# The counts of a threshold search, moved from behind the next unit's work to the head of their own step on ScalarE

## The chip, the core and the metric

The kernel runs on one core of one Trainium2 chip. Its engines work side by side, each through its own queue in order: TensorE (PE) multiplies matrices, VectorE (DVE), ScalarE (ACT) and GpSimd (POOL) work on elements, SyncE (SP) issues most DMAs. They wait for each other by semaphores. The metric is the device time of one execution in microseconds; lower is better.

## The reference

One inference step of one decoder layer: a prompt of 2048 tokens and 64 sampled tokens. From one normalised input come a sparse attention and a state-space mixer side by side, then an output projection and a squared-ReLU MLP of width 4096. The attention looks only at the 256 best earlier tokens of each row, chosen by an indexer:

```python
s = jnp.einsum('bqhd,bld->bqhl', qi, ki) * (IDX_DIM ** -0.5)
score = jnp.einsum('bqhl,bqh->bql', jax.nn.relu(s), wi) * (N_IDX_HEADS ** -0.5)
score = jnp.where(admissible[None], score, -jnp.inf)
_, idx = lax.top_k(score, topk)
valid = idx <= q_pos[None, :, None]
```

The attention's softmax then runs over the chosen tokens alone. Everything is float32.

## The kernel before

The prompt is cut in 16 tiles of 128 rows. For tiles 2 to 15 the kernel finds, for each row, the 256th best score bit by bit: DVE proposes a threshold (`trial`), an engine counts the scores above it over the whole width of the tile, DVE settles the bit (`turn`) and writes the next trial. The upper 19 bits of a tile are counted on ACT (`count_upper`, L1873, a Sign activation over 128 x 384 to 128 x 2048 elements with a sum), the lower 13 on DVE itself (L2242). Then DVE makes the mask (`choose`). The scores come from PE's index products (L1580), ACT's relu (L1886) and DVE's weighted accumulation (L2175, L2178).

One list, `plan`, sets the order of all engines. Each engine walks through it and does its own part of each unit:

- `("S", s, p, k)` is step k of the selection in stage s. In position p the tile p-1 of the stage is in its upper search, tile p-2 in its lower search, and tile p has its scores computed. Stage 0 has tiles 2 and 3, stages 1 to 3 have four tiles each. A tile has 20 steps and 19 counts.
- `W`, `N`, `M`, `U`, `D`, `E` are the main work on blocks of 512 tokens: output projection, transposes, norms, up and down projection, end. In each unit ACT first evicts what PE made for the unit ahead (L1811 for `U`, L1824 for `D`, two banks each), then splits float32 weights into a high half (L1768); DVE makes the low half (L2089) as soon as the high one is there. After a `U` ACT also makes the high half of the hidden values (L1840), around which POOL squares and subtracts (L1989, L1997). POOL adds the evicted partial sums (L2008).
- `A` units are the attention of four tiles, and others (`SF`, `GL`, ...) the sampled tokens.

`merge` distributes the S and A units over the main units of the three first blocks by given costs, so that the plan reads U S S U S S D S D S and the like. Stage 0 runs earlier, beside the sampled tokens. PE writes its products of main units to a ring of three banks (`RING`): it waits for an eviction before it fills a bank again.

On DVE, a step begins with the wait for the count of the step before (`count_ok`), the settling (L2185) and the next trial (L2194); then follow the lower count of the other tile, the accumulation of a score piece, and the settling of the lower bit. So trial k is written at the head of step k, and count k is wanted at the head of step k+1.

On ACT, count k of stages 1 to 3 stands behind ACT's work of the plan's next unit: `count_after` names for each S unit the unit behind which its count is issued, and `count_step` issues it. In stage 0 it stands in its own step, behind the relu.

Of the kernel before, what the change touches and what calls it, by code (L numbers as in the profile page):

```python
# [420 lines left out]
class Count:  # L421
# [9 lines left out]
    def wait(self):  # L431
        self.eng.wait_ge(self.sem, self.n)
# [350 lines left out]
def blend(nc, A, ident, par):  # L783
# [5 lines left out]
    BITS, UPPER = 32, 19  # L789
# [14 lines left out]
    SELECT = ((2, 3), (4, 5, 6, 7), (8, 9, 10, 11), (12, 13, 14, 15))  # L804
# [36 lines left out]
    def feed_units(g):  # L841
        T = nt(g)
        out = [(("W", g, 0, i), 5.4) for i in range(T)]

        at = [(2 * i, ("W", g, 1, i), 0.0) for i in range(T)] + [(2 * i + 12, ("N", g, i), 0.0) for i in range(T)]
        at += [(2 * i + 3 + k, ("M", g, i, k), 0.0) for i in range(T) for k in range(9)]
        out += [(u, c) for _, u, c in sorted(at, key=lambda x: (x[0], x[1][0] != "W", x[1][2]))]
        for j in range(NU):
            out += [(("U", g, j), 5.4)]
            if j % 2 and j >= 3:  # L850
                out += [(("D", g, j // 2 - 1, q), 2.7) for q in range(T)]
        at = [(2 * q, ("D", g, ND - 1, q), 2.7) for q in range(T)]
        at += [(min(2 * i + 3, 2 * T - 1) + k if k < 4 else max(2 * i + 7, 2 * T + i), ("E", g, i, k), 0.0) for i in range(T) for k in range(5)]
        at += [(2 * T - 2, ("F", g, T - 1), 0.0)] * (g == NG - 1)
        return out + [(u, c) for _, u, c in sorted(at, key=lambda x: (x[0], x[1][0] != "D", x[1][2]))]

    def merge(main, side):
        whole, share = sum(c for _, c in main), sum(c for _, c in side) * 1.04
        out, a, b, i = [], 0.0, 0.0, 0
        for u, c in main:  # L860
            out.append(u)
            a += c
            while i < len(side) and b + side[i][1] / 2 <= share * a / whole:
                out.append(side[i][0])
                b += side[i][1]
                i += 1
        return out + [u for u, _ in side[i:]]

    samples, first_side = sample_units(), select_units(0) + attend_units(0)
    plan = [u for u, _ in first_side[:2]] + [("SQ",)] + [u for u, _ in first_side[2:14]]  # L870
# [7 lines left out]
    place = {u: n for n, u in enumerate(plan)}  # L878
# [167 lines left out]
    with ExitStack() as ctx:  # L1046
# [197 lines left out]
        def sample_loads(eng, queue, u):  # L1244
            if u == ("SI", 3) and queue == "sp":
                eng.wait_ge(sc_ready, 3)
                load_index_keys(eng, 3)
            elif u == ("SF", 0):
                eng.wait_ge(spt_ld, 16)
                eng.wait_ge(wt_full, NC + 1)  # L1250
                load_pages(eng, 0, queue)
            elif u[0] == "SF" and N_GATE + 2 <= u[1] < N_GATE + 8:
                for i in range(2):
                    eng.wait_ge(so_st[i], 64 * ((len(BLOCKS) + 1 - i) // 2))
                load_pages(eng, u[1] - N_GATE - 1, queue)
            elif u[0] == "SC" and u[1] == CHOICE - 1:
                eng.wait_ge(smask_ok, 1)
                for i in (7, 8):
                    load_pages(eng, i, queue)
            elif u[0] == "SV":  # L1260
                r, c = u[1:]
                i = r * NC + c - 3 + SLOTS
                if 0 <= c - 3 < NC and i < NPAIR * NC:
                    eng.wait_ge(sv_ok, (NC + 1) * r + c - 2)
                    load_pages(eng, i, queue)

        with nc.Block() as block:
# [493 lines left out]
            def _(act):  # L1761
# [80 lines left out]
                def feed_part(u):  # L1842
                    kind, g = u[0], u[1] if len(u) > 1 else 0
                    behind(before[u])
                    for x in splits_at[u]:
                        split(x)
                    behind_late(before[u])
                    for f in feats_at[u]:
                        feature(*f)
                    if kind == "M" and u[3] == 0:  # L1850
                        act.wait_ge(free_act, freed_by[bank_no["W", g, 1, u[2]]][1])
                        wait(act, h_lo_ok, hid_done(g - 1, NU - 1) if g else 0)
                        square_sum(u)
                    elif kind == "M" and u[3] == 5:
                        act.wait_ge(res_ok, tile0(g) + u[2] + 1)
                        square_sum(u)
                    elif kind == "E" and u[3] == 0:
                        act.wait_ge(h_lo_ok, hid_done(g, NU - 1))
                        for h in range(2):
                            key = ("D", g, ND - 1, h, u[2])  # L1860
                            summed(act, key)
                        if u[2] == 4:
                            act.wait_ge(free_act, freed_by[bank_no["F", g, 4, 1]][1])
                        square_sum(u)
                    elif kind in "ME" and u[3] in (2, 7):
                        square_root(u)

                def count_upper(t, i):
                    n = turn_s[t]
                    if i == 0:  # L1870
                        act.wait_ge(causal_ok, n + 1)
                    act.wait_ge(trial_ok, UPPER * n + i + 1)
                    act.activation(junk_a[:, 0:width(t)], score[:, n % 3, 0:width(t)], ACT.Sign, bias=trial[:, 0:1].bitcast(F32),  # L1873
                                   accum_out=count[:, 0:1]).then_inc(count_ok, 1)

                def select_part(s, p, k):
                    ts = SELECT[s]
                    if p < len(ts) and k % piece_step(p) == 0 and k // piece_step(p) < len(pieces(ts[p])):
                        t = ts[p]
                        h, u = pieces(t)[k // piece_step(p)]  # L1880
                        r = piece_no[t, h, u]
                        wait(act, comb_ok, r - 2)
                        for b in range(2 * u, min(2 * u + 2, banks(t))):
                            i, w = index_bank[t, h, b], part_w(width(t), 512, b)
                            act.wait_ge(s_full, i + 1)
                            act.activation(relu[:, r % 2, 512 * (b - 2 * u):512 * (b - 2 * u) + w], sring[i % SRING][:, 0:w],  # L1886
                                           ACT.Relu).then_inc(s_free, 1)
# [21 lines left out]
                def attend_step(s, j):  # L1909
                    if (s, j - 1) in bank_of:  # L1910
                        keep_prob(*bank_of[s, j - 1])
                    if tile_at(s, j - 5) is not None:
                        keep_output(tile_at(s, j - 5))
                    if (s, j + 1) in bank_of and bank_of[s, j + 1][2] == 0:
                        raise_scores(*bank_of[s, j + 1][0:2])
# [40 lines left out]
                                src = ring[0][rows, b * 64:b * 64 + 64].rearrange("p (f a t) -> p f a t", a=2, t=DECT)[:, :, par, :]  # L1956
                                act.activation(aTs[rows, :, tok:tok + DECT], src, ACT.Copy).then_inc(aTs_ok, 1)

                def count_step(s, p, k):
                    if 1 <= p <= len(SELECT[s]) and k < UPPER:  # L1960
                        count_upper(SELECT[s][p - 1], k)


                counts = [u for u in plan if u[0] == "S"]
                count_after = {u: u if u[1] == 0 else plan[place[u] + 1] for u in counts}
                for u in plan:
                    if u[0] in SAMPLE:
                        sample_part(u)
                        sample_loads(act, "act", u)
                    elif u[0] == "S":  # L1970
                        select_part(*u[1:])
                        if count_after[u] == u:
                            count_step(*u[1:])
                    elif u[0] == "A":
                        attend_step(*u[1:])
                    elif u[0] != "AB":
                        feed_part(u)
                    v = plan[place[u] - 1]
                    if v[0] == "S" and count_after[v] == u:
                        count_step(*v[1:])  # L1980

            @block.gpsimd
            def _(pool):
# [507 lines left out]
```

## Time and profile before

| what | value |
|---|---|
| median of 3 runs | 3767.96 us (3766.81 to 3768.32) |
| the profiled execution | 3766.81 us, span 3765.1 us |
| PE busy | 3068.1 us (81%) |
| DVE busy | 2160.7 us (57%) |
| ACT busy | 1845.4 us (49%) |
| POOL busy | 1286.6 us (34%) |
| chain that ended last | PE 42%, DVE 18%, issue 12%, ACT 5% |
| counts on ACT (L1873) | 347.4 us, 266 of them |

The profile shows one execution. Busy time is the sum over an engine's instructions; an idle time is put down to what released the engine last. Shares over the whole span mix stages with different limits, so the stretches in which the search runs (1,060 to 1,350, 1,550 to 1,980 and 2,290 to 2,770 us) are read by themselves.

### The profile page before, as it was taken

To read this page: it belongs to the slowest core of one execution; us is meant where nothing else is said; L and a number is where in the kernel's file an instruction comes from. 1 tells how busy PE (TensorE), PEld (TensorE's weight loads), DVE (VectorE), ACT (ScalarE), POOL (GpSimd) and SP (SyncE) were. 2 spreads that over 40 slices of the span, in tenths; PEclk is the share of its full clock that TensorE was granted. 3 is DMA by queue.
4 is the path that set the end of the run, shared out by engine and by line. 5 is a ranking of instruction groups with operands and counts; after the bars stand their busy time and mean duration, and the time that the engine had idled before them with its cause. 6 is when DMAs were issued, how large, how long until landed. Compare 5 with 4: busy or idle time off the path is not lost.

```text
span 3765.1 us, 47305 instructions
## 1 busy us (share of the span) xinstructions
PE 3068.1 (81%) x15388; PEld 2414.3 (64%) x15388; DVE 2160.7 (57%) x4196; ACT 1845.4 (49%) x3065; POOL 1286.6 (34%) x1134
## 2 busy tenths in 40 slices
PE   7997535537778889997788999868888999789997
PEld 6886421214556668765577886546677888678885
DVE  4433952973356984467897443777995443643333
ACT  3322413722446755575674556756754554433333
POOL 1333510313013561252265114522663112235454
PEclk9998767767779999998899999989999999989998
DMA  4444344527332232123223112242222111522222
GB/s 153 141 138 166 64 153 108 135 68 222 99 113 76 81 94 68 55 78 136 97 77 95 54 43 63 81 148 69 72 90 83 54 40 50 177 81 87 79 79 76
DMA packets 201425, 361.56 MB, mean 96 GB/s; under 512 B 56202, under 2 KB 113612, under 8 KB 199740
## 3 DMA queue, kind: packets, MB, share of 16 engines
q1 hardware_dynamic: 182652, 332.01, 27.9%
q0 software_dynamic: 9312, 18.14, 1.5%
q10 hardware_dynamic: 9216, 8.39, 0.7%
q8 instruction: 124, 2.03, 0.2%
q14 instruction: 121, 0.99, 0.1%
HBM read 298.64 MB, written 67.01 MB: 97 GB/s over the span
## 4 chain that ended last, share of the span: by engine, by line
PE 42%; DVE 18%; issue 12%; ACT 5%; POOL 4%; DMA 2%; SPq 1%; ACTq 1%; POOLq 0%; DVEq 0%
PE r L1532 11%; PE r L1564 9%; PE po L1612 4%; PE r L1505 3%; PE tr L1603 3%; DVE junk_v_b L2242 3%; POOL acc_b L2008 2%; ACT junk_a_b L1873 2%; DVE trial_b L2194 2%; DVE up_b L2089 2%; DVE dn_b L2089 2%; PE sc L1580 1%; PE sc L1591 1%; PE sc L1590 1%; PE r L1675 1%
## 5 line engine op out<-in xcount | busy, mean ns | idle before, releaser
L1564 PE MATMUL r<-dn_b,h_b 128*128 128x512 f32 x2880 | 727.0, 408 | 111.8 <-DVE dn_b L2089 51.2
L1564 PEld LDWEIGHTS r<-dn_b,h_b 128*128 128x128 f32 x2880 | 551.4, 196 | 273.1 <-DVE dn_b L2089 61.7
L2008 POOL TENSOR_TENSOR acc_b<-acc_b,part_b 128x512 f32<-128x512 f32 x375 | 527.8, 1427 | 517.2 <-ACT part_b L1824 516.3
L1532 PE MATMUL r<-x_hi_b,up_b 128*128 128x512 f32 x2048 | 660.2, 396 | 7.6 <-DVE x_lo_b L2108 4.2
L1532 PEld LDWEIGHTS r<-x_hi_b,up_b 128*128 128x128 f32 x2048 | 389.2, 190 | 105.5 <-issue 13.0
L1873 ACT ACTIVATE junk_a_b<-score_b,trial_b 128x384 int8<-128x384 f32 (+13 forms) x266 | 347.4, 1306 | 148.5 <-DVE trial_b L2194 147.8
L1989 POOL TENSOR_TENSOR hr_b<-hr_b 128x512 f32<-128x512 f32 x128 | 153.5, 1199 | 738.4 <-ACT hr_b L1811 738.1
L1532 PE MATMUL r<-x_lo_b,up_b 128*128 128x512 f32 x1024 | 402.7, 393 | 0.0
L1824 ACT ACTIVATE part_b<-r 128x512 f32<-128x512 f32 x390 | 223.9, 594 | 225.0 <-PE r L1564 156.0
L1612 PEld LDWEIGHTS po<-V_sb,pT_b 128*128 128x128 f32 x2176 | 291.5, 195 | 23.2 <-issue 3.1
L1900 ACT ACTIVATE pT_b<-tr 128x512 f32<-128x512 f32 (+3 forms) x320 | 169.0, 528 | 259.5 <-PE tr L1603 257.8
L2089 DVE TENSOR_TENSOR up_b<-raw_b,up_b 128x1024 fp32r<-128x1024 f32 x136 | 202.0, 1485 | 157.9 <-ACT up_b L1768 156.5
L1612 PE MATMUL po<-V_sb,pT_b 128*128 128x64 f32 x2176 | 283.9, 271 | 3.7 <-DVE o_b L2259 3.3
L2273 DVE CUSTOM_DVE_ANT_0 prob_b<-sc,mk_b,mx_b 128x512 f32<-128x512 f32 (+3 forms) x192 | 124.9, 651 | 254.7 <-PE sc L1591 254.1
L2242 DVE TENSOR_SCALAR_CACHE_REDUCE junk_v_b<-score_b,trial_b 128x384 bf16<-128x384 f32 (+13 forms) x182 | 268.0, 1472 | 1.3
L1997 POOL TENSOR_TENSOR h_b<-hr_b,h_b 128x512 fp32r<-128x512 f32 x128 | 219.9, 1718 | 129.5 <-ACT h_b L1840 129.5
L2089 DVE TENSOR_TENSOR dn_b<-raw_b,dn_b 128x1024 fp32r<-128x1024 f32 x120 | 172.2, 1436 | 144.3 <-ACT dn_b L1768 142.6
L1532 PEld LDWEIGHTS r<-x_lo_b,up_b 128*128 128x128 f32 x1024 | 194.8, 190 | 39.3
L1603 PE MATMUL tr<-ident_sb,prob_b 128*128 128x128 f32 x1088 | 180.7, 282 | 33.2 <-ACT prob_b L1906 32.5
L1906 ACT ACTIVATE prob_b<-prob_b,nmx_b 128x128 f32<-128x128 f32 (+15 forms) x128 | 153.9, 1202 | 93.4 <-DVE nmx_b L2279 91.9
L2273 DVE CUSTOM_DVE_ANT_0 prob_b<-sc,mk_b 128x512 f32<-128x512 f32 (+3 forms) x128 | 82.1, 641 | 197.1 <-PE sc L1591 170.2
L375 PE MATMUL pp<-w_hi_sb,xT_hi_sb 128*128 128x512 f32 (+2 forms) x512 | 178.7, 349 | 5.0 <-ACT w_raw_sb L203 4.9
(385 smaller groups left out, 5696.3 us busy)
## 6 DMA issues: line engine op xcount, KB each, us to landing
raw_b<-w_up SPq DMA_DIRECT2D x128, 512.0 KB, 3.8
raw_b<-w_down SPq DMA_DIRECT2D x128, 512.0 KB, 3.5
raw_b<-w_out SPq DMA_DIRECT2D x64, 256.0 KB, 3.2
kv_b<-kv_pages SPq DMA_DIRECT2D x96, 128.0 KB, 4.0
kv_b<-kv_pages POOLq DMA_DIRECT2D x96, 128.0 KB, 3.8
x_tok_sb<-x_all SPq DMA_DIRECT2D x17, 512.0 KB, 4.5
xT_sb<-xT_all SPq DMA_DIRECT2D x17, 512.0 KB, 4.8
kic<-kidx_d SPq DMA_DIRECT2D x4, 2048.0 KB, 8.5
```

What stands on the lines that cost most here:

```text
L375: mm = pe.matmul(pp[j][:, 0:b - a], x[:, t % 2, k, :], w[:, k, a:b], start=n == 0, stop=n == 3 * KD - 1)
L1532: mm = pe.matmul(x[:], wt[:, c], y[:, k], start=k == n == 0, stop=(k, n) == (KD - 1, 2))
L1564: mm = pe.matmul(x[:], f[:, tok], w[:, col], start=c == n == 0, stop=(c, n) == (KQ - 1, 2))
L1603: mm = pe.transpose(x[:, (k - 4 * b) * P:(k - 4 * b + 1) * P], prob[:, n % 2, k * P:(k + 1) * P], ident[:])
L1612: mm = pe.matmul(po[:, h, :], pT[:, prob_no[t, h, b] % 3, k - 4 * b, :], R["V"][:, k, n:n + HD], start=k == 0, stop=k == t)
L1824: act.activation(dst, ring[bank_no[key] % RING][:], ACT.Copy).then_inc(free_act, 1)
L1873: act.activation(junk_a[:, 0:width(t)], score[:, n % 3, 0:width(t)], ACT.Sign, bias=trial[:, 0:1].bitcast(F32), accum_out=count[:, 0:1]).t ...
L1997: pool.tensor_tensor(z, s, a.bitcast(F32), ALU.subtract).then_inc(h_lo_ok, 1)
L2008: pool.tensor_tensor(dst, dst, part[:, add_no[key] % 2, :], ALU.add).then_inc(add_pool, 1)
L2089: dve.tensor_tensor(lo, raw_of(x), hi.bitcast(F32), ALU.subtract).then_inc(lo_ok, 1)
L2242: c.step(dve.tensor_scalar(junk_v[:, 0:width(t)], score[:, turn_s[t] % 3, 0:width(t)], trial[:, lower_trial(t)].bitcast(F32), 0.0, ALU.is_ ...
L2273: dve.tensor_tensor_reduce(out=prob[:, n % 2, 512 * b:512 * b + w], in0=sc[i % 2][:, 0:w], in1=mk[:, t % 2, 512 * b:512 * b + w], scale=1. ...
```

## The change

On ACT the count of step k is issued as the first thing of its own S unit: ahead of the relus of that unit, and ahead of all work of the next one. That holds for all stages. The diff:

```diff
--- before.py
+++ after.py
@@ -1875,6 +1875,8 @@
 
                 def select_part(s, p, k):
                     ts = SELECT[s]
+                    if 1 <= p <= len(ts) and k < UPPER:
+                        count_upper(ts[p - 1], k)
                     if p < len(ts) and k % piece_step(p) == 0 and k // piece_step(p) < len(pieces(ts[p])):
                         t = ts[p]
                         h, u = pieces(t)[k // piece_step(p)]
@@ -1956,28 +1958,16 @@
                                 src = ring[0][rows, b * 64:b * 64 + 64].rearrange("p (f a t) -> p f a t", a=2, t=DECT)[:, :, par, :]
                                 act.activation(aTs[rows, :, tok:tok + DECT], src, ACT.Copy).then_inc(aTs_ok, 1)
 
-                def count_step(s, p, k):
-                    if 1 <= p <= len(SELECT[s]) and k < UPPER:
-                        count_upper(SELECT[s][p - 1], k)
-
-
-                counts = [u for u in plan if u[0] == "S"]
-                count_after = {u: u if u[1] == 0 else plan[place[u] + 1] for u in counts}
                 for u in plan:
                     if u[0] in SAMPLE:
                         sample_part(u)
                         sample_loads(act, "act", u)
                     elif u[0] == "S":
                         select_part(*u[1:])
-                        if count_after[u] == u:
-                            count_step(*u[1:])
                     elif u[0] == "A":
                         attend_step(*u[1:])
                     elif u[0] != "AB":
                         feed_part(u)
-                    v = plan[place[u] - 1]
-                    if v[0] == "S" and count_after[v] == u:
-                        count_step(*v[1:])
 
             @block.gpsimd
             def _(pool):
```

All counts, relus and evictions are the same instructions as before, and the other engines' queues are unchanged. Two places on ACT show what moves. The first lies in a run of D and U units, in the selection of tile 14 (128 x 1920 scores; `relu_b` is the next tile's, `acc_b` the eviction of a D unit, `hr_b` that of a U unit, `dn_b` and `up_b` the high halves of weights). Before:

```order
L1886 ACTIVATE relu_b<-sc 128x512 [waits s_full_b,comb_ok_b]
L1886 ACTIVATE relu_b<-sc 128x512 [waits s_full_b]
L1824 ACTIVATE acc_b<-r 128x512 [waits ring_full_b] x2
L1768 ACTIVATE dn_b<-raw_b 128x1024 [waits ring_full_b,raw_ld0__b]
L1873 ACTIVATE junk_a_b,count_b<-score_b,trial_b 128x1920 [waits trial_ok_b]
L1811 ACTIVATE hr_b<-r 128x512 [waits h_lo_ok_b,ring_full_b]
L1768 ACTIVATE dn_b<-raw_b 128x1024 [waits ring_full_b,raw_ld1__b]
L1768 ACTIVATE up_b<-raw_b 128x1024 [waits ring_full_b,raw_ld2__b]
L1840 ACTIVATE h_b<-hr_b 128x512 [waits ring_full_b,sq_ok_b]
L1873 ACTIVATE junk_a_b,count_b<-score_b,trial_b 128x1920 [waits trial_ok_b]
```

And now, the rows of the same units:

```order
L1873 ACTIVATE junk_a_b,count_b<-score_b,trial_b 128x1920 [waits trial_ok_b]
L1888 ACTIVATE relu_b<-sc 128x512 [waits s_full_b,comb_ok_b]
L1888 ACTIVATE relu_b<-sc 128x512 [waits s_full_b]
L1824 ACTIVATE acc_b<-r 128x512 [waits ring_full_b] x2
L1768 ACTIVATE dn_b<-raw_b 128x1024 [waits ring_full_b,raw_ld0__b]
L1873 ACTIVATE junk_a_b,count_b<-score_b,trial_b 128x1920 [waits trial_ok_b]
L1811 ACTIVATE hr_b<-r 128x512 [waits h_lo_ok_b,ring_full_b]
L1768 ACTIVATE dn_b<-raw_b 128x1024 [waits ring_full_b,raw_ld1__b]
L1768 ACTIVATE up_b<-raw_b 128x1024 [waits ring_full_b,raw_ld2__b]
L1840 ACTIVATE h_b<-hr_b 128x512 [waits ring_full_b,sq_ok_b]
```

The count that stood behind the high half of `dn_b` now stands ahead of the relus of its own step, and the next one ahead of the eviction `hr_b`.

The second place is the end of a norm block (`x_hi_b` are its transposed tiles), where the selection of tile 14 begins with its first count, the one that also waits for `causal_ok`. Before:

```order
L1803 ACTIVATE x_hi_b<-r 128x4x128 [waits ring_full_b] x4
L1886 ACTIVATE relu_b<-sc 128x512 [waits s_full_b,comb_ok_b]
L1886 ACTIVATE relu_b<-sc 128x512 [waits s_full_b]
L1811 ACTIVATE hr_b<-r 128x512 [waits h_lo_ok_b,ring_full_b]
L1768 ACTIVATE up_b<-raw_b 128x1024 [waits ring_full_b,raw_ld2__b]
L1840 ACTIVATE h_b<-hr_b 128x512 [waits ring_full_b,sq_ok_b]
L1873 ACTIVATE junk_a_b,count_b<-score_b,trial_b 128x1920 [waits trial_ok_b,causal_ok_b]
```

And now:

```order
L1803 ACTIVATE x_hi_b<-r 128x4x128 [waits ring_full_b] x4
L1873 ACTIVATE junk_a_b,count_b<-score_b,trial_b 128x1920 [waits trial_ok_b,causal_ok_b]
L1888 ACTIVATE relu_b<-sc 128x512 [waits s_full_b,comb_ok_b]
L1888 ACTIVATE relu_b<-sc 128x512 [waits s_full_b]
L1811 ACTIVATE hr_b<-r 128x512 [waits h_lo_ok_b,ring_full_b]
L1768 ACTIVATE up_b<-raw_b 128x1024 [waits ring_full_b,raw_ld2__b]
L1840 ACTIVATE h_b<-hr_b 128x512 [waits ring_full_b,sq_ok_b]
```

The count has moved up past two relus, an eviction, a weight split and the high half of the hidden values.

## Rows read from the trace of the kernel before

**Rows 1.** The page's first line: the span of the profiled execution.
```profile
span 3765.1 us, 47305 instructions
...
```

**Rows 2.** Groups by line, 1000 to 3500 us; columns as in part 5 of the page.
```profile
...
L1873 ACT ACTIVATE junk_a_b<-score_b,trial_b 128x640 int8<-128x640 f32 (+11 forms) x228 | 322.0, 1412 | 121.6 <-DVE trial_b L2194 121.3
...
L2242 DVE TENSOR_SCALAR_CACHE_REDUCE junk_v_b<-score_b,trial_b 128x640 bf16<-128x640 f32 (+11 forms) x156 | 250.4, 1605 | 1.0
L1824 ACT ACTIVATE part_b<-r 128x512 f32<-128x512 f32 x340 | 194.2, 593 | 149.1 <-PE r L1564 91.2 <-POOL acc_b L2008 50.8 <-PE r L1559 6.2
...
L2089 DVE TENSOR_TENSOR up_b<-raw_b,up_b 128x1024 fp32r<-128x1024 f32 x119 | 178.5, 1500 | 112.0 <-ACT up_b L1768 110.6 <-DVE trial_b L2194 0.3
...
L2194 DVE SCALAR_TENSOR_TENSOR trial_b<-trial_b,turn_b 128x1 int32<-128x1 int32 x372 | 147.8, 397 | 12.8
...
L1768 ACT ACTIVATE up_b<-raw_b 128x1024 fp32r<-128x1024 f32 x119 | 125.3, 1053 | 4.1 <-PE r L1526 4.1
...
L1840 ACT ACTIVATE h_b<-hr_b 128x512 fp32r<-128x512 f32 x111 | 69.7, 628 | 30.5 <-POOL hr_b L1989 30.0
L2178 DVE SCALAR_TENSOR_TENSOR score_b<-relu_b,wi_sb,score_b 128x1024 f32<-128x1024 f32 (+7 forms) x60 | 69.3, 1154 | 5.7 <-ACT relu_b L1886 4.2
...
L2185 DVE TENSOR_SCALAR turn_b<-count_b 128x1 int32<-128x1 f32 x384 | 57.9, 151 | 135.9 <-ACT junk_a_b L1873 128.8
...
L1873 ACT ACTIVATION_READ_ACCUMULATOR junk_a_b<-score_b,trial_b 128x1 f32 x228 | 43.7, 191 | 0.0
...
```

**Rows 3.** Busy time in four stretches: PE, PEld, DVE, ACT, POOL, granted clock, DMA.
```profile
...
1200.00:1360.00 160.00, 136.84 (x543) 104.42 (x544) 146.08 (x301) 111.73 (x189) 95.80 (x69) 0.96 0.23 73
...
1830.00:1980.00 150.00, 131.77 (x521) 100.50 (x520) 137.51 (x233) 107.79 (x156) 78.82 (x56) 0.95 0.26 83
2290.00:2400.00 110.00, 104.61 (x406) 73.89 (x405) 51.39 (x84) 87.20 (x130) 65.85 (x48) 1.00 0.20 65
...
2550.00:2780.00 230.00, 198.13 (x758) 147.08 (x757) 196.48 (x271) 159.90 (x212) 121.62 (x80) 0.94 0.24 77
...
```

**Rows 4.** Waits, 1150 to 1340 us: us in total, times, longest.
```profile
...
DVE turn_b L2185 <- ACT junk_a_b L1873: 14.6, 17, 3.6
...
```

**Rows 5.** Waits, 2300 to 2450 us.
```profile
...
DVE turn_b L2185 <- ACT junk_a_b L1873: 43.2, 18, 4.8
...
```

**Rows 6.** Waits, 1830 to 1980 us.
```profile
...
DVE turn_b L2185 <- ACT junk_a_b L1873: 4.5, 6, 2.3
...
```

**Rows 7.** Waits, 2600 to 2780 us.
```profile
...
ACT junk_a_b L1873 <- DVE trial_b L2194: 23.7, 16, 2.6
...
DVE turn_b L2185 <- ACT junk_a_b L1873: 2.7, 4, 1.2
...
```

**Rows 8.** Timeline, 2600 to 2640 us: start, us, instruction, idle time before it.
```profile
...
2600.64 0.15 DVE L2185 TENSOR_SCALAR turn_b<-count_b 128x1 int32<-128x1 f32 x1 [1.21 <-ACT junk_a_b L1873]
...
2603.19 1.08 ACT L1824 ACTIVATE acc_b<-r 128x512 f32<-128x512 f32 x2
...
2605.32 1.23 DVE L2089 TENSOR_TENSOR dn_b<-raw_b,dn_b 128x1024 fp32r<-128x1024 f32 x1 [1.95 <-ACT dn_b L1768]
...
2607.12 0.15 DVE L2185 TENSOR_SCALAR turn_b<-count_b 128x1 int32<-128x1 f32 x1 [0.58 <-ACT junk_a_b L1873]
...
2623.19 1.09 ACT L1824 ACTIVATE part_b<-r 128x512 f32<-128x512 f32 x2
...
2623.84 3.03 PE L1564 MATMUL r<-dn_b,h_b 128*128 128x512 f32 x12 [1.74 <-ACT part_b L1824]
2623.86 3.19 POOL L2008 TENSOR_TENSOR acc_b<-acc_b,part_b 128x512 f32<-128x512 f32 x2 [2.04 <-ACT part_b L1824]
...
2624.75 1.07 DVE L2194 SCALAR_TENSOR_TENSOR trial_b<-trial_b,turn_b 128x1 int32<-128x1 int32 x1
...
```

**Rows 9.** Timeline, 1820 to 1830 us.
```profile
...
1823.27 0.60 ACT L1886 ACTIVATE relu_b<-tr 128x512 f32<-128x512 f32 x1 [9.63 <-PE tr L1580]
...
1826.22 0.15 DVE L2185 TENSOR_SCALAR turn_b<-count_b 128x1 int32<-128x1 f32 x1 [9.76 <-ACT junk_a_b L1873]
...
```

## The prediction

> **What bounds the kernel now.** I read the wait list first, since the change adds no instruction, then the windows of the stretches in which the search runs beside the feed-forward work, then a timeline of one such stretch. The counts of the first select stage are 38 of 266; the other 228 run beside the main work (the x228 in the count's row), between about 1,060 and 2,760 us [rows 2]. Those are the only stretches where the order on ScalarE (ACT) can matter. In them there are two regimes [rows 3]. In 2290 to 2400, where only one tile is in the search, PE is busy 104.6 of 110 us and DVE 51.4: PE bounds. In 1200 to 1360, 1830 to 1980 and 2550 to 2780, where a second tile is in its lower search on DVE, DVE is busy 146.1 of 160, 137.5 of 150 and 196.5 of 230 us; PE is at 85 to 88%. There the step of the search sets the pace, and PE loses time to late evictions and late weight splits.
>
> The wait list says who leads. Over the 228 counts ACT waits 121.3 us for a trial, and DVE waits 128.8 us for a count [rows 2]. By stretch it is very uneven: DVE waits 43.2 us for counts in 2300 to 2450, but only 4.5 us in 1830 to 1980 and 2.7 us in 2600 to 2780, where ACT waits 23.7 us for trials instead [rows 5 to 7]. So where DVE is the bound it hardly ever waits for a count; ACT runs ahead of it by up to a unit of the plan and idles at the count.
>
> **What the change does.** No instruction is added or removed on any engine, and PE, DVE, POOL and SP keep their order. On ACT the sequence "relu, work of the next unit, count k-1" becomes "count k, relu, work of the next unit". Seen as a cycle that is the same order; each slot holds the count of one step later. So the sum is not over durations but over two dependences. (a) DVE needs count k only at its next step, and now gets it a unit earlier: the wait of DVE gets shorter. (b) ACT needs trial k, which DVE writes at the head of the very same step, after the weight splits of the unit ahead; before, ACT asked for it only after the next unit's work. What is queued behind that waiting count on ACT: the relus, the evictions that free PE's three banks, and the high halves of the next weight split, for which DVE itself waits.
>
> **First stage (38 counts).** There the count already stood in its own step and only changes place with a relu of some 0.6 us (0.60 in the longest form, [rows 9]), at four steps, in a loop in which ACT has idle time at each step. I take 0, with bounds of -3 and +3 us. Its gate loop has no relu and keeps its order.
>
> **The loop that (b) closes.** Where a step is followed by a unit with a weight split, all of this is now in series: trial, count 1.41 + 0.19, two evictions 2 x 0.59 (they overlap to 1.1), high half 1.05, low half on DVE 1.50, settle 0.15 and trial 0.40 [rows 2]: 5.8 us. Before, ACT's evictions and the high half did not ask for trial k, so DVE's own work set the pace: settle 0.55, its lower count 1.6, settle 0.55, low half 1.5, together 4.2 us. The excess is 1.6 us. It is covered where the step also holds a score accumulation on DVE (the row of score_b, 1.15 us): then DVE's own work is 5.4 us or more.
>
> How often: of the 228, by the plan, 139 steps stand right ahead of a U or D unit, 72 ahead of another step, 17 ahead of W or E units. Of the 139, 78 stand ahead of a unit with splits; 21 of these hold an accumulation, 16 of the rest fall where only one tile is in the search, and 41 where DVE is the bound. Upper end of the term: 41 x 1.6 = +66 us. For the 16 the delay is ACT's: it waits for low half and settle (1.50 + 0.55) less its own copy of 0.63 [rows 2], some 1.4 us, 22 us in all if nothing hides it; PE is 95% busy there and ACT 79% (87.2 of 110) [rows 3], so most of it is hidden: I take +3.
>
> Part of the 66 is in the trace already. I walked one piece, from DVE's settle at 2600.6. Today DVE idles 1.95 us for the high half of dn_b, then 0.58 us for the count [rows 8]; from settle to settle it is 6.5 us. With count k first: count to 2.5 us after the settle, relus to 3.6, evictions to 4.7, high half to 5.7, low half to 7.0. The loss is 0.5 us, not 1.6, since waits of today go (the 0.58 us) or shift. Evictions start 1.0 us later (PE was still on the index product then). Further on, where four D units follow, it is worse for PE: today the eviction of 2623.19 releases PE, which has waited 1.74 us [rows 8]. In the new order it stands behind the count of the step whose trial is written at 2624.75 in 1.07 us, so it starts about 2624.75 + 1.07 + 2.1 + 1.1 = 2629.0 (count with its reading, two relus), some 5 to 6 us later, and PE with its three banks waits for it. Part of this comes back, because each tile has 20 steps but 19 counts, and because the next units are then led by DVE again. Half of the 66 us surviving is my estimate, between 0.5/1.6 of it at this one place and all of it at places without relu: +33.
>
> What (a) gives back: DVE's waits for counts in the stretches where it is the bound. These are 14.6 us in 1150 to 1340, 4.5 and 2.7 [rows 4, 6, 7], most of which end ahead of a split that is late anyway. One clear gain is the step after the norm block: DVE waits 9.76 us at 1826.22 for a count that stands behind a relu, which waits 9.63 us for PE's index product [rows 9]; now the count goes first. But DVE's next instructions need that relu or ACT's split, so some 2 us of it is gained, at two or three places. I take -6 us in all. The long waits in 2300 to 2450 cost nothing today, since PE is the bound.
>
> Sum: 0 + 33 + 3 - 6 = +30 us. The profiled execution took 3766.8 us (span 3765.1 [rows 1] and 1.7 around it); the median of the runs is 1.2 us above. Forecast: 3767.96 + 30 = 3798 us.
>
> **A rule weighed.** The trial write is a 128x1 operation: at 2624.75 it took 1.07 us while POOL's addition of 2623.86 ran, and its mean is 0.40 us [rows 2, 8]. ACT now waits on it with nothing ahead. The Trainium skill, "SBUF — State Buffer", Who interferes with whom, says that a DVE instruction with two SBUF inputs is blocked by a GpSimd instruction that reads SBUF until that one ends. This write has two such inputs, so the trace agrees; the low half has two as well. By that rule the new loop also depends on POOL's timing, and an unlucky phase adds up to one POOL addition; taken by the shortest writes instead, the loop would be some 0.2 us shorter, 10 us over the 57 uncovered places. The sum above uses the mean row.
>
> **Rivals.**
> 1. Neutral: the cycle is the same, DVE's waits for counts turn into waits for splits of the same length, as the walked piece nearly shows (0.5 us at a step), and PE's late evictions are made up by the empty slot of each tile. +5 us, 3773. For it: the walk. Against: ACT loses its lead of a unit, with DVE above 90% busy.
> 2. Faster: the trial, count, trial chain is what is late in stretches such as 1150 to 1340, and DVE works on instead of waiting. It would get the 14.6 + 4.5 + 2.7 us of the DVE-bound stretches whole, and little else: about -22 us, 3746. It decides if ACT reaches its counts later than DVE writes the trials, which 43.2 against 8.5 us says of the PE-bound stretch only; in the DVE-bound ones it is 2.7 against 23.7 the other way [rows 5, 7].
> 3. The full loop: all of the 66 is paid, with 16 of the 22 us of the light stretch and a few us on PE from gaps: +85, 3853. PE's granted clock is 0.94 to 0.96 in the DVE-bound windows and 1.00 in 2290 to 2400 [rows 3], so longer gaps may cost it clock as well, which is in this case. For it: the eviction 5 us late. Against: the walk.
>
> **How the numbers follow.** Forecast 0.52 (its own range 3776 to 3825), neutral 0.18, faster 0.13, full loop 0.17. Under and over 0.2% (7.5 us, what a measurement of this kernel can tell from no change): faster 0.13, same 0.18, slower 0.69. The range leaves out the far half of cases 2 and 3: 3756 to 3848.
>
> **What would show it.** If right: DVE's wait for counts falls from 128.8 to under 60 us; ACT's wait for trials rises from 121.3 to over 170 us; DVE's waits for ACT's high halves (dn_b, up_b) and PE's waits for ACT's evictions rise; the busy times stay; and the loss lies between 1,150 and 2,780 us, mostly where DVE was the bound, with the first stage unchanged. Wrong if the stretches keep their length (rival 1), if DVE's vanished wait shows up as shorter DVE-bound stretches (rival 2), or if the time moved lies in the attention stretches, where there are no counts.

## The result and the profile after

The changed kernel takes 3865.6 us (median of 4 runs, 3863.11 to 3868.6) against 3767.39 for the kernel before in the same runs: the ratio is 1.0263, with a 95% interval of 1.0245 to 1.0281. That is +98 us. The prediction said slower, by 30 us, with a range up to 3848; the direction holds, the time lies outside the range. Its third rival (the full loop, 3853) came nearest and is still 13 us short.

The page of the changed kernel: the span, the busy times (part 1), the granted clock in 40 slices (part 2), and two groups by line (part 5: busy us, mean ns, idle before).

```profile
span 3860.4 us, 47305 instructions
...
PE 3103.5 (80%) x15388; PEld 2432.5 (63%) x15388; DVE 2157.8 (56%) x4196; ACT 1849.5 (48%) x3065; POOL 1270.2 (33%) x1134
...
PEclk9998777668788899998889999988888999989998
...
L1564 PE MATMUL r<-dn_b,h_b 128*128 128x512 f32 x2880 | 765.0, 423 | 176.8 <-ACT part_b L1824 83.9
...
L1873 ACT ACTIVATE junk_a_b<-score_b,trial_b 128x384 int8<-128x384 f32 (+13 forms) x266 | 348.1, 1308 | 303.2 <-DVE trial_b L2184 291.5
...
```

The span has grown by 95.3 us over [rows 1]. DVE, ACT and POOL do the same work in nearly the same busy time (2.9 us less on DVE, 16.4 less on POOL, 4.1 more on ACT). PE has 35 us more busy time for the same 15388 matmuls, and the rest is idle time. Both sit in one group: L1564, the products of the D units. Before, that row of the page read:

```profile
L1564 PE MATMUL r<-dn_b,h_b 128*128 128x512 f32 x2880 | 727.0, 408 | 111.8 <-DVE dn_b L2089 51.2
```

So this group alone is 38.0 us busier (a mean of 423 ns for 408) and has 65.0 us more idle time ahead of it: 103 us, against 95 us of span. The first reading of a slower kernel can thus be short: find the group of the bounding engine whose idle time has grown.

Now the waits between 1,000 and 2,900 us (waiting line, releaser: us in total, times, longest). First the rows of the kernel before that [rows 2] does not show:

```profile
PE r L1564 <- ACT part_b L1824: 65.9, 36, 4.3
...
DVE up_b L2089 <- ACT up_b L1768: 57.1, 17, 9.0
PE r L1564 <- DVE dn_b L2089: 51.2, 18, 10.5
DVE dn_b L2089 <- ACT dn_b L1768: 48.7, 30, 4.1
...
PE r L1564 <- ACT hr_b L1811: 6.1, 6, 1.7
PE r L1564 <- ACT acc_b L1824: 5.9, 4, 2.4
```

And after, with line numbers of DVE 10 lower:

```profile
ACT junk_a_b L1873 <- DVE trial_b L2184: 265.4, 168, 11.5
DVE dn_b L2079 <- ACT dn_b L1768: 143.5, 49, 7.8
PE r L1564 <- ACT part_b L1824: 103.2, 39, 5.6
DVE up_b L2079 <- ACT up_b L1768: 91.4, 33, 8.6
DVE turn_b L2175 <- ACT junk_a_b L1873: 50.8, 47, 4.8
...
PE r L1564 <- ACT hr_b L1811: 40.5, 18, 3.9
...
PE r L1564 <- DVE dn_b L2079: 29.8, 21, 4.5
...
PE r L1564 <- ACT acc_b L1824: 10.5, 3, 4.9
```

The waits moved as the prediction asked: DVE's wait for counts fell from 128.8 [rows 2] to 50.8 us, ACT's wait for trials rose from 121.3 to 265.4, DVE's waits for the high halves rose from 48.7 to 143.5 (`dn_b`) and from 57.1 to 91.4 (`up_b`). But PE's wait for low halves (`dn_b`) fell, from 51.2 to 29.8 us. What rose on PE is the wait for evictions: of D units by 37.3 us (65.9 to 103.2) and of U units by 34.4 (`hr_b`, 6.1 to 40.5). The loop closes through DVE, and its bill comes through the banks. One sign is not there: PE's busy time did not stay. And of the loss a third lies where DVE was not the bound (34 us, by an experiment below).

The busy time of two of the stretches (PE, PEld, DVE, ACT, POOL, granted clock, DMA) can be set beside [rows 3]. They begin in about the same part of the program and hold less of it (x482 for x543 matmuls in the first), so compare shares and not sums. By their start times, the 543 matmuls that began between 1200 and 1360 us now take from 1203 to 1381, and the 405 of 2290 to 2400 from 2341 to 2464:

```profile
1225.00:1385.00 160.00, 131.48 (x482) 98.27 (x481) 127.25 (x263) 98.22 (x163) 83.62 (x61) 0.88 0.20 66
...
2342.00:2455.00 113.00, 97.81 (x367) 68.67 (x366) 47.22 (x75) 80.74 (x119) 55.80 (x44) 0.97 0.20 63
```

DVE was busy 91% of the first stretch (146.1 of 160 us) and is now busy 80% (127.3 of 160): it is no longer close to being the bound. PE was 95% busy in the second and is 87%. The clock that was granted fell from 0.96 to 0.88 and from 1.00 to 0.97.

**Where it accrues.** PE's stream of matmuls is the same in both kernels, so the n-th matmul of one can be set against the n-th of the other. The difference of their start times, worked out from both traces, is a staircase: -4 us at 575, -3 at 1150, +23 at 1325, +18 at 1550, +41 at 1725, +38 at 1800, +50 at 1975, +50 at 2250, +73 at 2450, +72 at 2550, +95 at 2750 and +95 at the end (us of the trace before). It is flat in the first stage, whose counts run from 573 to 776 us, in the attention stretches and in the norm blocks. By the kind of unit, between 1,000 and 2,800 us:

```
D unit of its group of four | units | later than before, us
D0                          |   40  |  -19
D1                          |   40  | +108
D2                          |   39  |  +16
D3                          |   39  |   -3
all other matmuls           |       |   -8
```

The whole loss, and some more that D0 gives back, stands at D1, the second D unit of each group. By the plan, 23 of the 40 D1 units stand right behind a step that issues a count: they hold +107.5 us, 4.7 us each. The other 17, nine of them behind a step that has no count to issue, hold +0.5 us together. Of D1's 108 us, 80 are longer idle time ahead of its matmuls and 28 are matmuls that follow each other more slowly.

That slower pace has two levels. In the kernel before, 170 of the 3072 matmuls of L1564 are followed by the next start 0.40 to 0.46 us later, nearly all others 0.22 to 0.25; in the changed kernel 296 are. Between 1,000 and 2,900 us these widely spaced matmuls form 25 rows in sequence before and 45 after, and 23 and 41 of the rows start within 2 us behind a stop of PE of 1 us or more. So the lower pace comes behind the stops; the next part shows it in one group, with the clock.

**One group, line by line.** The third block's fourth group is a clear case, since PE starts D0 in both kernels as soon as the low half is there (2679.18 before, 2762.10 after: 82.9 us later). Before (start, us, instruction, idle time ahead of it):

```profile
2676.41 1.99 ACT L1873 ACTIVATE junk_a_b<-score_b,trial_b 128x2048 int8<-128x2048 f32 x1
...
2677.91 1.22 DVE L2089 TENSOR_TENSOR dn_b<-raw_b,dn_b 128x1024 fp32r<-128x1024 f32 x1
2678.39 0.58 ACT L1811 ACTIVATE hr_b<-r 128x512 f32<-128x512 f32 x1
...
2679.18 8.50 PE L1564 MATMUL r<-dn_b,h_b 128*128 128x512 f32 x30 [2.59 <-DVE dn_b L2089]
...
2683.72 1.06 ACT L1824 ACTIVATE part_b<-r 128x512 f32<-128x512 f32 x2
...
2692.78 1.65 PE L1564 MATMUL r<-dn_b,h_b 128*128 128x512 f32 x6 [0.99 <-ACT part_b L1824]
```

After:

```profile
2760.82 1.23 DVE L2079 TENSOR_TENSOR dn_b<-raw_b,dn_b 128x1024 fp32r<-128x1024 f32 x1 [1.16 <-ACT dn_b L1768]
...
2761.97 1.22 DVE L2079 TENSOR_TENSOR up_b<-raw_b,up_b 128x1024 fp32r<-128x1024 f32 x1
...
2762.10 3.06 PE L1564 MATMUL r<-dn_b,h_b 128*128 128x512 f32 x12 [0.44 <-DVE dn_b L2079]
2762.26 2.07 POOL L1987 TENSOR_TENSOR h_b<-hr_b,h_b 128x512 fp32r<-128x512 f32 x1 [1.37 <-ACT h_b L1840]
...
2763.28 1.07 DVE L2184 SCALAR_TENSOR_TENSOR trial_b<-trial_b,turn_b 128x1 int32<-128x1 int32 x1
...
2764.38 2.00 ACT L1873 ACTIVATE junk_a_b<-score_b,trial_b 128x2048 int8<-128x2048 f32 x1 [2.20 <-DVE trial_b L2184]
2766.38 0.57 ACT L1811 ACTIVATE hr_b<-r 128x512 f32<-128x512 f32 x1
...
2767.10 2.79 PE L1564 MATMUL r<-dn_b,h_b 128*128 128x512 f32 x6 [1.94 <-ACT hr_b L1811]
...
2772.41 1.06 ACT L1824 ACTIVATE part_b<-r 128x512 f32<-128x512 f32 x2
...
2773.04 2.52 PE L1564 MATMUL r<-dn_b,h_b 128*128 128x512 f32 x7 [3.14 <-ACT part_b L1824]
```

Before, the eviction of the last U unit (`hr_b`) starts 0.8 us ahead of D0, and PE runs 30 matmuls without a stop. After, the same eviction starts 4.3 us behind D0's start: ACT had to wait 2.20 us for a trial, which DVE wrote only behind the low halves of two weights (2760.82 to 2763.19), and then counted for 2.0 us. A U unit fills one of the three banks and not two (L1811 evicts 128 times for 128 units); a D unit fills two. So D0 still finds banks; D1's first bank is the one that holds that U unit, its second the first that D0 filled. PE stops for 1.94 us and again for 3.14 us, and the six matmuls in between take 2.79 us, where six at full pace take 1.65 (2692.78, before). The granted clock was 1.00 while D0 ran (2762.1 to 2765.1 us) and 0.52 over these six (2767.1 to 2769.9). Earlier in the group the long U units (some 5.5 us each on PE) leave ACT time to be late; D1 is where PE catches up with it.

### The profile page after: what moved, and what is told of

It reads as the page before. It is cut to its first block, busy times and chain, and to the rows that moved or that the text cites. A ratio compares the mean times of both kernels' runs of the same rounds, so it can differ in the third digit from the quotient of the medians.

```text
span 3860.4 us, 47305 instructions
## 1 busy us (share of the span) xinstructions
PE 3103.5 (80%) x15388; PEld 2432.5 (63%) x15388; DVE 2157.8 (56%) x4196; ACT 1849.5 (48%) x3065; POOL 1270.2 (33%) x1134
## 4 chain that ended last, share of the span: by engine, by line
PE 37%; DVE 21%; issue 13%; ACT 6%; POOL 4%; DMA 2%; SPq 1%; ACTq 1%; POOLq 0%; DVEq 0%
PE r L1564 9%; PE r L1532 8%; PE po L1612 4%; DVE junk_v_b L2232 3%; PE tr L1603 3%; PE r L1505 3%; DVE trial_b L2184 3%; POOL acc_b L1998 3%; DVE dn_b L2079 2%; DVE up_b L2079 2%; PE sc L1591 1%; PE sc L1590 1%; ACT junk_a_b L1873 1%; PE r L1675 1%; ACT dn_b L1768 1%
## 5 line engine op out<-in xcount | busy, mean ns | idle before, releaser
L1564 PE MATMUL r<-dn_b,h_b 128*128 128x512 f32 x2880 | 765.0, 423 | 176.8 <-ACT part_b L1824 83.9
L1564 PEld LDWEIGHTS r<-dn_b,h_b 128*128 128x128 f32 x2880 | 573.7, 204 | 353.2 <-ACT part_b L1824 101.4
L1998 POOL TENSOR_TENSOR acc_b<-acc_b,part_b 128x512 f32<-128x512 f32 x375 | 514.0, 1390 | 561.5 <-ACT part_b L1824 561.2
L2079 DVE TENSOR_TENSOR up_b<-raw_b,up_b 128x1024 fp32r<-128x1024 f32 x136 | 193.5, 1423 | 191.4 <-ACT up_b L1768 190.8
L1908 ACT ACTIVATE prob_b<-prob_b,nmx_b 128x128 f32<-128x128 f32 (+15 forms) x128 | 153.9, 1203 | 94.6 <-DVE nmx_b L2269 93.1
L2184 DVE SCALAR_TENSOR_TENSOR trial_b<-trial_b,turn_b 128x1 int32<-128x1 int32 x434 | 173.1, 399 | 14.9
```

The source lines that it names most:

```text
L1564: mm = pe.matmul(x[:], f[:, tok], w[:, col], start=c == n == 0, stop=(c, n) == (KQ - 1, 2))
L1998: pool.tensor_tensor(dst, dst, part[:, add_no[key] % 2, :], ALU.add).then_inc(add_pool, 1)
L2079: dve.tensor_tensor(lo, raw_of(x), hi.bitcast(F32), ALU.subtract).then_inc(lo_ok, 1)
L2184: ins = dve.scalar_tensor_tensor(out=trial[:, new], in0=trial[:, now], scalar=as_int(flip), in1=turn[:, k:k + 1], op0=ALU.bitwise_xor, op1 ...
```

## The experiments

All variants start from the kernel before. A function says where on ACT the count of a step `u` goes, `v` being the plan's next unit; the first stage keeps its order except where told:

```diff
+                def spot(u, v):
+                    if u[1] == 0: return "own"
+                    return "late"          # the kernel before
                 for u in plan:
...
                     elif u[0] == "S":
+                        count_at(u, "head")
                         select_part(*u[1:])
+                        count_at(u, "own")
...
                 def feed_part(u, count_now):
                     behind(before[u])
+                    count_now("evict")
                     for x in splits_at[u]:
                         split(x)
                     behind_late(before[u])
```

"head" is the place in the changed kernel, "late" that of the kernel before, behind all of the next unit. In the expectations "bank theory" is that PE lacks the banks which ACT frees late, "loop theory" that of the prediction: the low halves come late.

### Which counts

Only the 71 counts whose next main unit is D0 or D1 at the head (where another step stands between, in its own step behind the relus), and the complement:

```diff
-                    return "late"
+                    w = v
+                    while w[0] == "S": w = plan[place[w] + 1]
+                    hit = w[0] == "D" and w[3] < 2
+                    return ("head" if v == w else "own") if hit else "late"   # complement: "late" if hit else "head"
```

> Only the 71 counts whose next main unit is the first or second D unit of its group of four go to the head of their step; the other 157 stay where the kernel before has them. In the changed kernel's trace all of the loss of some 100 us stands at the second D unit (D1), 31 times 3.5 us. Bank theory: PE needs for D1 the banks that ACT frees in its D0 and D1 slots, and a count with its wait for the trial now stands ahead of those evictions; then these 71 counts carry it: +80 to +105 us against before. Loop theory (that of the prediction: trial, count, eviction, high half, low half in series, at every unit with a split): only D0's split is touched, +10 to +25 us.

> The complement: the 157 other counts at the head of their step, the 71 ahead of D0 and D1 as before. Bank theory: -5 to +15 us against before. Loop theory: +70 to +90 us, since all U units with their two splits keep the new order.

Measured: 3852.1 and 3817.4 us against 3773.1, ratios 1.0204 (1.0186 to 1.0222) and 1.0114 (1.0097 to 1.0131), that is +79 and +44 us. The first is just under the bank theory's lower edge (+80) and far over the loop theory's 10 to 25: under a third of the counts bring four fifths of the loss, 96 us of it at D1. The second fits neither. Matmul by matmul, its loss is at D2 (+63 us), hardly at D1 (+13), and D0 gains 31. The edit offers a reason: where the order goes over from "late" to "head", two counts follow each other without work between, and the second stands ahead of D2's evictions. So D1 is not special by itself; the first D unit whose evictions stand behind a count that waits for its trial pays. The same double stands ahead of D0 in the first variant. That may be why the two add up to more than 98; no run tests it.

The counts ahead of units with weight splits (U, W, D0) late, all others at the head:

```diff
+                    hit = w[0] in "WUD" and splits_at.get(w)
+                    return "late" if hit else "head"
```

> Counts ahead of a unit with weight splits (U, D0, W) as before, all others (D1, D2, D3, E) at the head of their step. Loop theory: nothing is left of the loop, 0 to +10 us against before. Bank theory: the count ahead of D1's eviction stays in the new place, the one ahead of D0's does not: +25 to +70 us, at D1 and nowhere else.

Measured: 3823.0 us, 1.0136 (1.0119 to 1.0153), +50 us: 64 at D1 and 18 at D2, with 19 given back at D0. That is in the bank theory's range, though not at D1 alone. With no unit's high half behind its own step's count, half of the loss is there. The loop as the prediction wrote it is not needed for it.

### Evictions first

```diff
-                    return "late"
+                    return "evict" if v[0] in "WNMUDEF" else "late"
```

> Counts of the later three stages stand in the next unit, directly behind its evictions and ahead of its weight splits (in the kernel before: behind the splits and the hidden high half). Bank theory: evictions wait for no count of their own slot, so -10 to +20 us against before. Loop theory: the high halves, and with them DVE's low halves, stand behind count and trial as in the changed kernel, +50 to +90 us.

Measured: 3806.6 us, 1.0083 (1.0066 to 1.01), +33 us. Against the changed kernel 65 of 98 us are back, and D1's loss is 14 us in place of 108. What is left lies between the two theories' ranges, 13 us over the bank theory's most and 17 under the loop theory's least. The high halves behind the count probably cost something too: DVE's waits for them are 88.1 us (`dn_b`) and 74.7 (`up_b`) here, for 48.7 and 57.1 before.

### Which stretches

Only the counts of the first tile of each later stage at the head (`u[2] == 1`), and only those of the other three (`u[2] > 1`).

> Only the counts of each later stage's first tile go to the head of their step, where no second tile is in its lower search and PE was the bound. The prediction took +3 us for them. The staircase of the changed trace says more: about 15 us in 1575 to 1650 and 10 us in 2290 to 2400, so +25 to +35 us by the bank theory.

> Only the counts of the second to fourth tile of each later stage go to the head of their step, where DVE is over 85% busy. The prediction took +27 us for them (33 of loop less 6 given back). By the bank theory +60 to +75 us, at D1.

Measured: 3799.6 and 3827.0 us against 3765.2, ratios 1.0084 (1.0067 to 1.0101) and 1.0167 (1.0149 to 1.0185): +34 and +62 us. They add up to 96 of the 98, and both lie in the ranges expected from the staircase. The prediction took the stretches in which PE was 95% busy for safe; 57 of the 228 counts lie there and cost 0.60 us each, the other 171 cost 0.36 each.

### The trial earlier

If ACT's wait for the trial is the cause, the trial has to come earlier. DVE can settle a bit at the end of a step, ahead of the next unit's low halves; DVE then waits for the count within the step, so on ACT nothing may stand ahead of the count that needs what DVE does later. With the count at the head of its own step that holds. ACT as in the changed kernel, and on DVE:

```diff
                 def select_part(s, p, k):
...
-                    if 1 <= p <= n and 1 <= k <= UPPER:
-                        t = ts[p - 1]
-                        dve.wait_ge(count_ok, UPPER * turn_s[t] + k)
-                        settle(0, t, BITS - k)
+                    if s == 0:
+                        settle_upper(s, p, k)      # the four lines above, as a function
...
                         choose(ts[p - 2], k - LOWER)
+                    if s:
+                        settle_upper(s, p, k + 1)
```

> ACT's order of the changed kernel (count first in its own step), and DVE settles the bit and writes the next trial at the end of a step, ahead of the low halves of the next unit, in the three later stages; before, at the head of the next step, behind them. Trial theory: the loss at D1 comes from the trial that stands behind the low halves, so that ACT's count, and behind it the eviction, starts late; then the trial is there when ACT comes, ACT's wait for it falls from 275 us to under 100, and at least 60 of the 98 us are won back: 3770 to 3810. Rival, order alone: the count itself ahead of the eviction is what costs (2 us of activation in the slot), whatever the trial does: it stays at 3850 to 3870. Third way: DVE's wait for the count moves ahead of the low halves and PE waits for these: over 3870.

Measured: 3773.8 us against 3765.2, ratio 1.0014 (1.0004 to 1.0024). Of the 98 us, some 90 are gone, with ACT's order untouched. ACT's idle time ahead of counts fell from 275.2 us to 168.0, not under 100 as expected, and D1's loss from 108 to 30 us. "Order alone" has fallen: most of the loss is the trial that the count waits for. The count's place ahead of the evictions is not free, though, as the next variant shows.

Both together, early settling and the count behind the evictions (`"evict"` in main units, else `"head"`; the first stage as in the kernel before):

> The same early settling on DVE, and ACT's count directly behind the evictions of the next unit, ahead of its splits. Trial theory: evictions wait for no count of their own slot and the count for no low half: 3740 to 3785, perhaps below the kernel before. Order alone: as the run with the count behind the evictions, 3795 to 3815. Third way (low halves behind DVE's wait for a count that now stands behind evictions): 3820 or more.

Measured: 3731.0 us (3727.14 to 3735.5), ratio 0.9903 (0.9886 to 0.9919): 34 us faster than the kernel before, the best of all, and 9 us under the range expected. With the trial early, moving the count behind the evictions is thus worth 43 us (+9 to -34), and with the trial late 65 (+98 to +33); early settling is worth some 90 us with the count first and 67 with the evictions first. The loss has both parts, and they overlap in part. Its waits in the same stretch, and its page:

```profile
DVE turn_b L2193 <- ACT junk_a_b L1875: 130.4, 67, 10.2
...
ACT junk_a_b L1875 <- DVE trial_b L2202: 103.0, 69, 11.1
...
PE r L1564 <- ACT part_b L1824: 63.7, 41, 6.4
...
PE r L1564 <- DVE dn_b L2097: 42.5, 18, 10.5
...
DVE dn_b L2097 <- ACT dn_b L1768: 26.0, 37, 3.0
```

```profile
span 3733.8 us, 47312 instructions
...
PE 3063.0 (82%) x15388; PEld 2408.8 (65%) x15388; DVE 2157.3 (58%) x4196; ACT 1840.3 (49%) x3065; POOL 1288.4 (35%) x1134
```

DVE waits as long for counts as before the change (130.4 for 128.8), and it does not matter. ACT waits less for trials, DVE less for high halves (26.0 for 48.7), and PE less for either.

Which evictions does that version need? Behind the evictions only where the next unit is a D, and only where it is a U, both with early settling:

> Early settling on DVE; the count stands behind the evictions only where the next unit is a D, else at the head of its own step. Bank theory: PE runs short of banks in D units alone, so nearly all of the gain of the variant with both stays: 3725 to 3750 by a before of 3767. If the evictions of U units matter as much, 3745 to 3775.

> The complement: behind the evictions only where the next unit is a U, in D units the count at the head of the step ahead, with early settling. Bank theory: like early settling alone, +0 to +12 us against before (3767 to 3779). If U units matter, -10 us or better.

Measured: 3761.5 and 3780.8 us against 3769.9, ratios 0.9978 (0.9968 to 0.9988) and 1.0027 (1.0015 to 1.004): -8 and +11 us. The bank theory missed in the first: evictions of D units alone do not carry the gain, and its other case, that those of U units matter as much (3745 to 3775), holds; the second lies in the bank theory's range. Against early settling alone (+9), the count behind the evictions gives 17 us at D alone, loses 2 at U alone, and gives 43 at both. With D alone PE's wait for low halves in L1564 is 55.0 us, with both it is 42.5; with U alone its wait for D evictions is 83.7 us, with both 63.7. Each place seems to need the other, and the 34 us is no sum of two parts. Why is open.

### Count or relu first

The count in its own step everywhere, but behind the relus:

```diff
-                    return "late"
+                    return "own"
```

> The count stays in its own step in all stages, but behind the step's relus, as the first stage has it in the kernel before; only the order of count and relu differs from the changed kernel. If the relu is no part of it, as the walk of the loop has it, the time is that of the changed kernel, 3855 to 3875 against a before of 3767. If counts ahead of relus cost (DVE's accumulation and the evictions wait for both), it is 20 us or more below; if they help (count fills ACT's wait for the index product, 9.6 us behind each norm block), 10 us or more above.

Measured: 3892.2 us against 3769.9, ratio 1.0327 (1.0305 to 1.0349): +122 us, 24 more than the changed kernel. The third expectation holds: the changed kernel's order of count and relu is the better one. A count ahead of the relus fills ACT's wait for PE's index product: between 1,000 and 2,900 us ACT's waits for it ahead of relus are 78.4 us in the changed kernel and 140.7 in this one (127.0 before).

## Why the prediction went wrong

- **The first stage: 0.** Right. Its counts run from 573 to 776 us, and between 573 and 800 the difference changes by 0.3 us. The 4 us by which PE is ahead there arose before the first count; runs whose first stage is that of the kernel before are up to 5.6 us off at that place too.
- **The dependence (b), and what is queued behind it.** Right as a mechanism. Relus, evictions and high halves were named; so was the lost lead of ACT, and the waits moved as listed.
- **The loop's term, +33.** This is the step that failed. The 171 counts of the DVE-bound stretches cost 62 us. The term priced an excess of DVE's own time at units with splits, 1.6 us, and halved it after one walked piece in which DVE lost 0.5 us. But DVE was not the engine that had to be followed to the end. The same walk found the eviction 5 to 6 us late for PE and let it go with "part of this comes back". It hardly does: PE pays 4.7 us at each of the 23 D1 units that stand right behind a count, and the main thing that comes back is 19 us at D0, where PE arrives later and finds its low half ready. The price was in the walk; it belonged in the sum with its count.
- **The light stretches, +3.** Failed as well: they cost 34 us. That PE was 95% busy there hid nothing: the late evictions in front of short D units reached PE all the same, 13.5 us between 2290 and 2400 alone. ACT's slack, 79% busy, is an average over U units, where it has time, and D units, where it has none. A smaller part is a wait that the prediction left out: in the three later stages ACT waits 6.5 us in all for POOL's causal mask of a stage's first tile, three times.
- **What (a) gives back, -6.** No run measures the whole term. One part of it, the count ahead of the relus, was put at some 2 us at two or three places and is worth some 24 us (the "own" variant). That DVE waits less for counts gave nothing that shows: these waits fell by 78 us in the changed kernel and are back in the fastest version.
- **The clock.** It was placed in the third rival without a size. The matmuls of L1564 took 38 us more: a term that the sum did not have. Their busy time follows the kernel's time: 721.8 us in the fastest version, 727.0 before, 743.3 with evictions first, 749.9 with the later tiles only, 765.0 after, 768.5 in the "own" variant. That is more than a third of the loss. No run changed the clock alone. That the gaps cause it is argued, from this row of six kernels and from the rows of widely spaced matmuls, which nearly all start right behind a stop.
- **The rule on the shared port.** The trial's write took 1.07 us at 2763.28, and POOL's subtraction ran from 2762.26 to 2764.33: it ended with it. By the Trainium skill, "SBUF — State Buffer", Who interferes with whom, a DVE instruction with two SBUF inputs contends with a GpSimd instruction that reads SBUF, and one of them waits until the other ends; the trace agrees here. The mean of all such writes rose from 397 to 431 ns in the lines between 1,000 and 3,600 us: 12 us over 372 writes, so at most a small part of the 98 us. (The 10 us beside the sum are something else, what the loop would save with the shortest writes.)

Of the cases, the neutral one and the faster one fell with the staircase. What the sum lacked was a term that adds up the late evictions: the plan has 23 D1 units right behind a count, and by the 5 to 6 us of the walked piece they come to 115 to 138 us, against 107.5 measured there. The stated range ends 80 us over the kernel before.

## What to carry to other kernels

When a cyclic order between two engines is rotated, the instructions and their places look the same, but each dependence gets one slot shorter or longer. List for each engine what it may be ahead of the other by, and follow the shortened one to the engine that bounds, with the number of times: with a small ring of banks a late eviction counts nearly in full where the bounding engine runs through short units (here 4.7 us of the 5 to 6 that were read off the trace). A search step on the path should be settled as early as its input allows, and its bulky side work placed behind what frees buffers; here both together gave 1%, where either alone was slower than the kernel before (+9 and +33 us).

## What the runs showed of the hardware

The time that TensorE needs for the same matmuls is not a constant to take from the trace before: in the stretch after 1,200 us its granted clock fell from 0.96 to 0.88 when the stops at its D units grew by some 2 to 5 us each, and 2880 equal instructions of one line cost 38 us more. Matmuls of 128x512 followed each other at 0.22 to 0.25 us, or at 0.40 to 0.46, which is TensorE at its upper and its lower clock (2.4 and 1.2 GHz). The sum of the prediction had only the idle time, so it missed this part of the loss.
